# Five key tiles of the third layer as products of 512 and 256 columns into two banks each

### What is the reference?

```python
def hybrid_layer(x, rel_bias, norm_mix_g, w_in, ...):
    h = rmsnorm(x, norm_mix_g)
    proj = h @ w_in
    q_m, k_m, v_m, if_pre, o_pre, q_a, k_a, v_a, gate_pre = jnp.split(
        proj, _split_points(IN_SIZES), axis=-1)
    ...
    hm = mlstm_cell(q_m, k_m, v_m, ig, lf)
    ...
    for g, (window, dilation) in enumerate(ATTN_GROUPS):
        ...
        o_g, lse_g = dilated_window_attention(q_a[:, :, g], k_a[:, :, g], v_a[:, :, g],
                                              tab, window, dilation)
    ...

def dilated_window_attention(q, k, v, bias_tab, window, dilation):
    ...
    s = jnp.einsum('brhnqd,brhnkd->brhnqk', qb, kk) * (dh ** -0.5) + bias
    ...
```

### What was edited?

Key tiles 1 to 5 are made by a new function. Both activation parts are passed in one matmul of 512 columns with the high weights: columns 0 to 255 of the bank get the product with the high activations, columns 256 to 511 that with the low ones. A matmul of 256 columns with the low weights adds to the first half. Each block of 128 outputs has a bank of its own, so a tile takes a pair, (4, 5) or (6, 7) in turn. ScalarE copies the second halves out, VectorE adds the first halves to them, and GpSimd multiplies the sums by the row scale. The logits wait for GpSimd's tiles.

```diff
+            def both_parts(name, x, b):
+                c = index[name]
+                hi, lo = slot(c, KT, 256)
+                weights(c)
+                for nt in range(2):
+                    out = open_bank(f"{name}.{nt}", b + nt)
+                    for k in range(KT):
+                        nc.tensor.matmul(out, hi[:, k, nt * P:nt * P + P], x[:, :, k, :], start=k == 0, stop=False)
+                    for k in range(KT):
+                        ins = nc.tensor.matmul(out[:, 0:SEQ], lo[:, k, nt * P:nt * P + P], x[:, 0, k, :],
+                                               start=False, stop=k == KT - 1)
+                    close_bank(ins, f"{name}.{nt}")
+                chunk_done[c] = full[f"{name}.1"]
...
             for j in range(1, 6):
-                feature_major(f"ka{j}", xA, 4 + (j + 2) % 4)
+                both_parts(f"ka{j}", xA, (6, 4)[j % 2])
...
                 wait_read(f"qa{j}.0")
-                wait_read(f"ka{j}.0")
+                pe.wait_ge(*(done[f"C.ka{j}"] if j else read["ka0.0"]))
...
+            def scale_tiles():
+                pool.wait_ge(*read["C.rs"])
+                for name in tile_order:
+                    j = int(name[2])
+                    for nt in range(2):
+                        pool.wait_ge(*read[f"{name}.{nt}"])
+                    v = C[name[0:2]][:, 2 * j:2 * j + 2, :]
+                    run(T(v, v, row_scale.unsqueeze(1).to_broadcast([P, 2, SEQ]), ALU.mult), done[f"C.{name}"])
...
+            def half_copy(name, out):
+                for nt in range(2):
+                    act.wait_ge(*full[f"{name}.{nt}"])
+                b = bank[f"{name}.0"]
+                run(out, psum[:, b:b + 2, SEQ:512], ACT.Copy, done[f"C.{name}.half"])
...
             for j in range(1, 6):
                 ahead(f"ka{j}")
+                tile_half(f"ka{j}")
...
+            def parts_added(name, out):
+                dve.wait_ge(*done[f"C.{name}.half"])
+                for nt in range(2):
+                    run(V.tensor_tensor(out[:, nt, :], psum[:, bank[f"{name}.{nt}"], 0:SEQ], out[:, nt, :], ALU.add),
+                        read[f"{name}.{nt}"])
+
             def attention_copy(name):
                 low_ahead(name)
+                j = int(name[2])
+                if name in tile_order:
+                    parts_added(name, C["ka"][:, 2 * j:2 * j + 2, :])
+                    return
                 dve.wait_ge(*full[f"{name}.0"])
```

More of the change, by code:

```diff
@@ L433, in program @@
         plan("v_ones_written", ["C.ones"])
+        tile_order = [f"ka{j}" for j in range(1, 6)]
+        plan("dilated_tile_half", [f"C.{n}.half" for n in tile_order])
+        plan("dilated_tile_scaled", [f"C.{n}" for n in tile_order])
         plan("output_gate_ready", ["C.so"])
@@ L1696, in scale_queries @@
                         done[f"A.qn{j}"] if blk else None)
+            def scale_tiles():
[6 more added lines that the diff above has]
+                    run(T(v, v, row_scale.unsqueeze(1).to_broadcast([P, 2, SEQ]), ALU.mult), done[f"C.{name}"])
             for c in range(NC):
+                if chunks[c]["name"] == "ffn.g0":
+                    scale_tiles()
                 if chunks[c]["name"] in ("wo0", "wo1"):
@@ L2239, in _, with tile_half @@
             ahead("ka0")
+            def half_copy(name, out):
[3 more added lines that the diff above has]
+                run(out, psum[:, b:b + 2, SEQ:512], ACT.Copy, done[f"C.{name}.half"])
+            def tile_half(name):
+                half_copy(name, C[name[0:2]][:, 2 * int(name[2]):2 * int(name[2]) + 2, :])
             def mlstm(h):
@@ L2981, in _ @@
             run(V.tensor_copy(neg_row[:, SEQ:SEQ + P], neg_row[:, P:SEQ]), done["C.nm"])
+            def parts_added(name, out):
[3 more added lines that the diff above has]
+                        read[f"{name}.{nt}"])
             def attention_copy(name):
                 low_ahead(name)
+                j = int(name[2])
+                if name in tile_order:
+                    parts_added(name, C["ka"][:, 2 * j:2 * j + 2, :])
+                    return
                 dve.wait_ge(*full[f"{name}.0"])
-                j = int(name[2])
                 src = bk(f"{name}.0", 0, 512).rearrange("p (a b) -> p a b", b=SEQ)
```

### Where does the old version spend its time?

How to read it: one execution, slowest core, us unless ns; L and a number is a source line. 1 busy time by engine, 2 the same in 40 slices (tenths; PEclk the granted TensorE clock), 3 DMA queues, 4 the chain that set the end, 5 groups by cost and what they waited for, 6 DMA issues and landing times.

```text
span 1103.6 us, 17798 instructions
## 1 busy us (share of the span) xinstructions
PE 1090.9 (99%) x6977; PEld 973.0 (88%) x6977; DVE 757.8 (69%) x1054; ACT 600.3 (54%) x788; POOL 149.6 (14%) x113
## 2 busy tenths in 40 slices
PE   8999999999999999999999999999999999999997
PEld 7868888888998888888889999898899989999997
DVE  6774665656668466656557878576587577988884
ACT  6574644444698464444455546555555357546454
POOL 4652000000377220000030000000000002000003
PEclk9999999999999999999999999999999999999999
DMA  9836565556433156565645654446653556545631
GB/s 303 289 117 123 188 223 191 191 190 233 138 106 129 33 161 217 187 195 189 200 154 191 191 158 144 131 153 231 201 166 121 168 214 229 200 176 196 226 136 39
DMA packets 138929, 194.00 MB, mean 176 GB/s; under 512 B 7163, under 2 KB 113112, under 8 KB 138860
## 3 DMA queue, kind: packets, MB, share of 16 engines
q1 hardware_dynamic: 129004, 184.02, 50.7%
q10 hardware_dynamic: 9248, 8.95, 3.2%
q0 software_dynamic: 608, 0.08, 0.1%
HBM read 191.90 MB, written 6.37 MB: 180 GB/s over the span
## 4 chain that ended last, share of the span: by engine, by line
PE 91%; ACT 4%; DVE 4%; issue 1%; DVEq 0%; ACTq 0%
PE psum L628 22%; PE psum L629 22%; PE psum L630 22%; PE psum L842 11%; PE psum L846 6%; ACT arena L1755 3%; PE psum L716 2%; PE psum L746 1%; PE psum L1392 1%; PE psum L1419 1%; DVE arena L2711 1%; DVE st L2710 1%; PE psum L1353 0%; PE psum L904 0%; PE psum L906 0%
## 5 line engine op out<-in xcount | busy, mean ns | idle before, releaser
L2417 DVE TENSOR_TENSOR wlo<-raw,whi 128x2048 fp32r<-128x2048 f32 (+1 forms) x134 | 302.4, 2264 | 134.8 <-ACT whi L1769 133.7
L1769 ACT ACTIVATE whi<-raw 128x2048 fp32r<-128x2048 f32 (+1 forms) x149 | 277.4, 1871 | 174.0 <-PE psum L630 126.3
L628 PE MATMUL psum<-xA,whi 128*128 128x256 f32 x840 | 239.2, 285 | 0.0
L630 PE MATMUL psum<-xA,wlo 128*128 128x256 f32 x840 | 237.6, 283 | 0.0
L629 PE MATMUL psum<-xA,whi 128*128 128x256 f32 x840 | 237.6, 283 | 0.0
L1726 POOL TENSOR_TENSOR wlo<-raw,whi 128x288 fp32r<-128x288 f32 (+3 forms) x43 | 81.8, 1930 | 746.5 <-ACT whi L1769 746.2
L628 PEld LDWEIGHTS psum<-xA,whi 128*128 128x128 f32 x840 | 160.3, 191 | 2.9 <-DVE wlo L2648 0.9
L629 PEld LDWEIGHTS psum<-xA,whi 128*128 128x128 f32 x840 | 160.4, 191 | 1.1
L630 PEld LDWEIGHTS psum<-xA,wlo 128*128 128x128 f32 x840 | 160.3, 191 | 0.1
L842 PE MATMUL psum<-xA,whi 128*128 128x512 f32 x512 | 122.5, 390 | 0.0
L628 PE MATMUL psum<-whi,xC 128*128 128x512 f32 (+1 forms) x296 | 114.5, 387 | 0.0
(11 more groups left out here) (311 smaller groups left out, 1685.7 us busy)
## 6 DMA issues: line engine op xcount, KB each, us to landing
raw<-in_w_in SPq DMA_DIRECT2D x42, 1024.0 KB, 5.0
raw<-in_mlp_w_up SPq DMA_DIRECT2D x32, 1024.0 KB, 5.3
raw<-in_mlp_w_down SPq DMA_DIRECT2D x32, 1024.0 KB, 4.8
raw<-in_w_gate SPq DMA_DIRECT2D x11, 1024.0 KB, 5.2
raw<-in_w_up SPq DMA_DIRECT2D x11, 1024.0 KB, 6.4
down_raw<-in_w_down SPq DMA_DIRECT2D x6, 1024.0 KB, 8.1
arena<-in_w_down SPq DMA_DIRECT2D x5, 1024.0 KB, 8.3
raw<-in_b_w_o SPq DMA_DIRECT2D x4, 1024.0 KB, 5.0
```

The source lines that it names most:

```text
L628: nc.tensor.matmul(out, lh, rh, start=start, stop=False, skip_group_check=skip)
L630: return nc.tensor.matmul(out, ll, rh, start=False, stop=stop, skip_group_check=skip)
L1769: nc.scalar.activation(whi[split_of[c]][:, 0:n], raw_bufs[raw_of[c]][:, 0:n], ACT.Copy).then_inc(hi_sem, 1)
L2417: V.tensor_tensor(wlo[split_of[c]][:, 0:n], raw_bufs[raw_of[c]][:, 0:n], f(whi[split_of[c]][:, 0:n]), ALU.subtract).then_inc(lo_sem["dve"], 1)
```

### What were the times without the change?

| what | before |
|---|---|
| time, median of 3 runs | 1107.2 us (1105.87 to 1107.56) |
| the profiled execution | 1105.73 us, span 1103.6 us |
| TensorE (PE) busy | 1090.9 us, 99% of the span |
| weight load (PEld) busy | 973.0 us, 88% |
| VectorE (DVE) busy | 757.8 us, 69% |
| ScalarE (ACT) busy | 600.3 us, 54% |
| GpSimd (POOL) busy | 149.6 us, 14% |
| granted TensorE clock, mean | 0.999 |

### What was predicted before the run?

TensorE was taken to bound the kernel. The terms -1.05 + 1.6 + 0.9 gave +1.4 us at most, of which +1.1 was taken, for 1108.3 us with a range of 1106.2 to 1110.5 us.

### Did it help?

The kernel needs nearly the same time, 0.43% more.

The change made the kernel slower, by some 0.4%. It took 1110.88 us (median of 7 runs, 1110.69 to 1112.5) beside 1107.42 us for the kernel before (1105.87 to 1107.56); the ratio is 1.0043, with a 95% interval of 1.0033 to 1.0052. Of 1107.42 us that is 4.8 us, with 3.7 to 5.8 as the interval. The two medians lie only 3.46 us apart, because the executions of each kernel fall into two groups some 1.6 us apart, and the median before stands in its upper group (1107.2 to 1107.56 us) and the median after in its lower one (1110.69 to 1111.02 us); like group against like, the change costs 4.7 to 4.9 us.

A forecast was written before the change was run, and what follows sets the result against it.

The forecast's parts named there:

- The shapes: On TensorE's five key tiles: a 512- and a 256-column matmul replace three of 256, saving about 1.05 us.
- The third tile's wait: At the third key tile TensorE waits 1.6 us for the first tile's bank, wanted at 732.6, free near 734.2 us.
- GpSimd off the path: GpSimd's scaling of the key tiles lies off the path, since the logits come 25 us later; nothing was added for it.
- the strongest way to a clear loss: GpSimd's multiplications slow VectorE's subtractions, the weight supply slips, waits double: about 1110.5 us; slower by over 0.2% had chance 0.23.
- The wait ahead of the value products: After the transposes, done at 752.5 us, TensorE waits another 0.9 us for VectorE's fifth-tile reads, ending at 753.3 us.
- The discount: In the final sum: the terms came to +1.4 us at most, and +1.1 us was taken.

### Why was the prediction wrong?

The main cause of the slowdown is GpSimd's scaling of the tiles, at 3.4 of the 4.8 us. Its multiplications ran at the same time as VectorE's norms and weight subtractions and made these 3.15 us longer in sum. VectorE therefore read the fifth tile 2.46 us later than before, the value products stood waiting for that tile's banks, and the clock fell after the wait. With the five multiplications put after VectorE's read of the fifth tile, and nothing else changed, the kernel went from 1.0043 to 1.0012 of the time before. The 1.20 us that its trace still shows over the kernel before is about the 1.1 us that the forecast added up without this effect.

**The shapes: right, a little too large.** The forecast took 5.55 us for a tile of 512- and 256-column matmuls, after an earlier stage, and 1.05 us for five. Unhindered tiles took 5.58 us, and five would have saved 0.88 us.

**The third tile's wait: right.** It was put at 1.6 us, because the first tile's pair is read late. The trace has 1.27 us of idling there, and 1.73 us of loss for the third and fourth tile with what follows from it.

**GpSimd off the path: wrong, and the step that failed.** The forecast said that GpSimd's scaling lies off the path because the logits come 25 us later. That is true of its results and not of its effect on VectorE. The forecast did name that effect, as the strongest way to a clear loss, but left it out of its sum and gave a loss of over 0.2% a chance of only 0.23. The 1110.5 us that it gave for that case come near the measured 1110.88 us partly by luck: both waits were to double, which by its own terms makes about 1111 us, while in the trace the first stayed near its size, the second came to almost three times its own, and the clock, which was no term, took 1.57 us. A subtraction of 2.29 us took 3.27 us beside a multiplication, and four norms took 2.62 us instead of 1.76. The Trainium skill states in "SBUF — State Buffer", section "Who interferes with whom", that a VectorE instruction with two SBUF inputs contends with a GpSimd instruction that reads SBUF. By that rule the subtraction can be held up, as both its inputs lie in SBUF, and the trace agrees: 3.27 us against 2.29. The eight operations with an input in PSUM took 4.12 us beside the multiplications when these were put later, against 4.13 us in the kernel before.

**The wait ahead of the value products: mis-sized because of it.** The forecast named it and put it at 0.9 us, though its own times (753.3 and 752.5 us) give 0.8. It was 4.27 - 1.67 = 2.60 us. A subtraction that ends late also frees its raw buffer late: the one of 743.34 us ended at 746.61, and the chain of waits goes on from there through a transfer, 3.05 us for which it shows no releaser, and ScalarE's high part to the last subtraction ahead of the fifth tile's read. That one ended at 756.37 us; the forecast's end of the read, 753.3 us, less two adds of 0.5 us puts it at 752.3 us, which with the 2.00 us by which the stretch begins later in this trace is 754.3 us. With the first value products in banks 6 and 7 the wait is gone, though VectorE is as slow as before, and the kernel ran at 1.0000 of the time before.

**The clock: not thought of.** The forecast added waits as if they cost only their own length. After the long wait the granted clock went to 0.50, the 1.2 GHz level, for about eight value products, and these lost 28.99 - 27.42 = 1.57 us. With ten matmuls of no use put into the wait, the value products started as late but lost nothing (27.41 us). The Trainium skill says in "TensorE: Matmul & The Clock Gate", section "HAM oscillation — how this bites in real kernels", that waits for transfers between groups of matmuls sent TensorE back to the slow clock; the trace shows the same after this wait for banks, and not after the 1.27 us one at the third tile, where the granted clock stayed at 1.00. The two waits differ in more than length: the long one came behind 16 transposes, the short one behind products of a key tile.

**The discount: wrong in direction.** The sum of its terms came to 1.4 us as an upper bound, and 1.1 us was taken without a reason for the difference. The terms as measured add up: -0.88 + 1.73 + 2.60 + 1.57 = 5.02 us in the trace, against 4.8 us by the ratio.

**The gain had little room.** This bears on the idea behind the change as well. With the tiles spread over three pairs of banks, and so without any wait for a bank, the kernel took 1.0004 of the time before (0.9994 to 1.0014). The fourth tile then waited 1.21 us for VectorE's weight subtraction. In the kernel before, that subtraction ended at 738.45 us for a tile that began at about 738.6 us, so TensorE was 100% busy there with hardly 0.2 us between VectorE's delivery and its own need. Part of the 1.21 us is GpSimd's again, as the norms ahead of the subtraction took 0.85 us longer beside a multiplication. Without a wait the fourth tile would have begun 17.20 us after the last mLSTM product (737.22 + 2.79 - 722.81). With GpSimd's scaling put later the subtraction ended at 17.55 us, so by an estimate from these times a wait of about 0.35 us would be left, and some of the 0.88 us with it. No run has both, so whether the shapes can gain here stays open.

### What carries over to other kernels?

Work moved to an idle engine isn't free merely because its result is needed late: look at what the engine beside it does in the same microseconds, and place the work where that engine reads PSUM or idles. Before counting a gain on a busy TensorE, compare when the next weights are ready with when they are needed; if the two lie 0.2 us apart, as here, part of the gain becomes a wait. And price a wait of TensorE with what the clock does after it, which here added 1.57 us to 2.60 us.

### What did the runs show of the hardware that was not expected?

- VectorE and GpSimd slowed each other here when both read SBUF: a 128x2048 subtraction went from 2.29 to 3.27 us and a 128x256 norm, in the chain of waits, from 0.42 to 1.28 us, while GpSimd's multiplication of 128x512 took between 1.29 and 2.24 us. The longest multiplications were those that began just after a 128x1024 product on VectorE, which kept its 1.22 us. Operations of VectorE with an input in PSUM kept their time (4.12 us for eight).
- The clock fell after TensorE had been idle for 2.36 us behind 16 transposes, and only some 1.2 us after it had begun again; about eight matmuls of 512 columns then took 0.43 us each instead of 0.23. It did not fall after 1.27 us of idling behind products of a key tile, nor after 1.75 us in the kernel with the later wait filled.
- On the path a 512-column and a 256-column matmul together cost 2.79 / 8 = 0.349 us, three 256-column ones 0.360 us: 3% for one weight load less of three.
